# Later convolution steps in the mixer, and another order of the expert bodies in the loop's code

## What was changed

Three things change. VectorE does steps 21 to 24 instead of 21 to 28 ahead of the compressed softmax; steps 25 to 27 follow behind the softmax, where 29 and 30 stood, and the rounds of attention hold one step in each of rounds 0 to 3 and two in each of rounds 4 to 7, instead of one in each. The last step named, 39, has no operations. TensorE's idle matmuls ahead of the softmax (`keep_warm`) go from 24 to 14. In the expert loop of ScalarE, VectorE and TensorE the outer branch is turned round, so that the MIXED and TWO bodies come first in the code and the SMALL and ONE bodies behind them.

```diff
@@ ScalarE, and the same in VectorE and TensorE
-                with act.If(kind <= ONE):
+                with act.If(kind >= MIXED):
+                    with act.If(kind == MIXED):
+                        mixed(e, before)
+                    with act.Else():
+                        large(e, before, 2)
+                with act.Else():
                     with act.If(kind == SMALL):
                         small(e, before)
                     with act.Else():
                         large(e, before, 1)
-                with act.Else():
-                    with act.If(kind == MIXED):
-                        mixed(e, before)
-                    with act.Else():
-                        large(e, before, 2)
@@ VectorE
             split_lo(13)
-            conv_steps(21, 24)
-            conv_steps(24, 29)
+            conv_steps(21, 25)
             dve.wait_ge(kv_ps, 2)
...
             split_lo(14)
-            conv_steps(29, CONV_W)
+            conv_steps(25, 28)
             split_lo(15)
...
                 if m < 6:
                     att_scores(m + 2)
-                conv_steps(CONV_W + m, CONV_W + m + 1)
-                if m == LATE - 1:
+                conv_steps(28 + m + max(m - 4, 0), 29 + m + max(m - 3, 0))
+                if m == 7:
                     ch.wait()
                     v.tensor_copy(st[:, 61:62], yT[:, 2, 0:1]).then_inc(conv_vec, 1)
                 att_out(m)
@@ TensorE
             last.then_inc(sc_ps, 1)
-            keep_warm(24)
+            keep_warm(14)
             pe.wait_ge(pc_sb, 1)
```

More of the change, by code:

```diff
@@ L1558, in _ @@
                 enter(e, kind)
-                with dve.If(kind <= ONE):
+                with dve.If(kind >= MIXED):
+                    with dve.If(kind == MIXED):
+                        mixed(e, before)
+                    with dve.Else():
+                        large(e, before, 2)
+                with dve.Else():
                     with dve.If(kind == SMALL):
@@ L1563, in _ @@
                         large(e, before, 1)
[L1564 to L1568, removed]
             add_out(NE, comb_banks(1), range(4))
@@ L2238, in _ @@
                 after = pe.value_load(flag[0:1, bass.ds(e + 2, 1)], min_val=0, max_val=NONE)
-                with pe.If(kind <= ONE):
+                with pe.If(kind >= MIXED):
+                    with pe.If(kind == MIXED):
+                        mixed(e, before, after)
+                    with pe.Else():
+                        large(e, before, after, 2)
+                with pe.Else():
                     with pe.If(kind == SMALL):
@@ L2243, in _ @@
                         large(e, before, after, 1)
[L2244 to L2248, removed]
             before = pe.value_load(flag[0:1, NE:NE + 1], min_val=0, max_val=NONE)
```

## The program it belongs to

```python
# compressed branch: softmax over 15 blocks, masked, then zeroed by the mask
s_c = jnp.einsum('bghtd,bgnd->bghtn', q, kc) * scale
p_c = jnp.where(c_mask, masked_softmax(s_c, c_mask, -1), 0.0)
o_c = jnp.einsum('bghtn,bgnd->bghtd', p_c.astype(vc.dtype), vc)
...
# the other half of the mixer: 512 channels, 31 taps
c = a * jax.nn.sigmoid(b)
c = lax.conv_general_dilated(c, conv_w, window_strides=(1,), padding=[(CONV_WIDTH - 1, 0)],
                             dimension_numbers=('NWC', 'WIO', 'NWC'),
                             feature_group_count=CONV_CH) + conv_b
c = jax.nn.silu(layer_norm(c, conv_ln_g, conv_ln_b))
return jnp.concatenate([o_attn, c], axis=-1) @ w_out
...
# each expert: the rows that the router sends to it
return (jax.nn.silu(x @ w_gate) * (x @ w_up)) @ w_down
```

## Where the time went without the edit

| | |
|---|---|
| time, median of 3 runs | 1554.54 us (1551.28 to 1559.53) |
| profiled execution | 1555.07 us, span 1553.2 us |
| granted TensorE clock, mean | 0.964 |
| TensorE busy | 1387.3 us (89%) |
| VectorE busy | 1066.4 us (69%) |
| ScalarE busy | 862.8 us (56%) |
| chain that ended last | PE 65%, DVE 17%, ACT 9%, issue 4%, DMA 2% |
| DMA | 424.21 MB, mean 273 GB/s; the instruction queues 0.63 MB of it |

### One profiled run, no edit

The page is one execution under the profiler, slowest core; times in us unless marked ns, Lnnn a source line. Parts: engine busy times, 40 slices in busy tenths (PEclk is TensorE's granted clock), DMA queues, the critical chain, the costliest instruction groups (busy, mean ns, idle before and its releaser), DMA issues.

```text
span 1553.2 us, 21800 instructions
## 1 busy us (share of the span) xinstructions
PE 1387.3 (89%) x6825; PEld 984.2 (63%) x6826; DVE 1066.4 (69%) x1003; ACT 862.8 (56%) x885; POOL 229.1 (15%) x176
## 2 busy tenths in 40 slices
PE   8987899999898788679998888889999999888886
PEld 8976778888777544445665444446788788444442
DVE  4898455545574777267775776876888888876775
ACT  5335444434533565346665666665777677666663
POOL 0780000000000300020000500601500600600000
PEclk9987899999999799889999999999999999999999
DMA  9731135555408499747775999999999899999993
GB/s 322 245 108 55 50 128 189 189 189 189 137 27 299 134 389 396 273 142 256 257 262 194 330 396 393 395 397 391 395 379 340 316 374 350 339 393 396 393 394 125
DMA packets 200608, 424.21 MB, mean 273 GB/s; under 512 B 9886, under 2 KB 46962, under 8 KB 200562
## 3 DMA queue, kind: packets, MB, share of 16 engines
q1 hardware_dynamic: 195732, 419.57, 74.8%
q10 hardware_dynamic: 4830, 4.00, 0.8%
HBM read 422.49 MB, written 1.05 MB: 273 GB/s over the span
## 4 chain that ended last, share of the span: by engine, by line
PE 65%; DVE 17%; ACT 9%; issue 4%; DMA 2%; ACTq 1%; DVEq 1%; POOL 0%; SPq 0%; POOLq 0%
PE ps L1580 15%; PE ps L1582 14%; PE ps L1581 14%; DVE w_lo L1007 7%; PE ps L2027 5%; ACT w_hi L555 5%; PE ps L2028 4%; DVE raw L1077 2%; DMA raw<-in_moe_w_up 2%; PE ps L1985 2%; PE ps L2096 2%; PE ps L2147 2%; PE ps L2133 2%; ACT raw L853 1%; DVE w_lo L1001 1%
## 5 line engine op out<-in xcount | busy, mean ns | idle before, releaser
L1007 DVE TENSOR_TENSOR w_lo<-raw,w_hi 128x2048 fp32r<-128x2048 f32 x266 | 599.8, 2286 | 153.5 <-ACT w_hi L555 153.4
L555 ACT ACTIVATE w_hi<-raw 128x2048 fp32r x266 | 505.1, 1914 | 113.7 <-PE ps L1582 33.1
L1580 PE MATMUL ps<-w_hi,ra 128*128 128x512 f32 (+2 forms) x704 | 277.3, 394 | 20.5 <-issue 12.0
L2027 PE MATMUL ps<-w_hi,ra 128*128 128x512 f32 x490 | 209.2, 427 | 83.4 <-DVE w_lo L1007 81.4
L1581 PE MATMUL ps<-w_lo,ra 128*128 128x512 f32 (+2 forms) x704 | 269.9, 383 | 0.0
L1582 PE MATMUL ps<-w_hi,ra 128*128 128x512 f32 (+2 forms) x704 | 269.7, 383 | 0.0
L1001 DVE TENSOR_TENSOR w_lo<-raw,w_hi 128x2048 fp32r<-128x2048 f32 x62 | 142.8, 2307 | 94.3 <-ACT w_hi L550 94.1
L2027 PEld LDWEIGHTS ps<-w_hi,ra 128*128 128x128 f32 x490 | 94.0, 192 | 179.1 <-DVE w_lo L1007 143.5
L2028 PE MATMUL ps<-w_lo,ra 128*64 128x512 f32 x490 | 195.7, 399 | 0.0
L1580 PEld LDWEIGHTS ps<-w_hi,ra 128*128 128x128 f32 (+1 forms) x704 | 131.2, 186 | 70.0 <-issue 32.2
L550 ACT ACTIVATE w_hi<-raw 128x2048 fp32r<-128x2048 f32 x62 | 118.6, 1916 | 69.7 <-PE ps L1582 68.3
(11 more groups left out here) (276 smaller groups left out, 1677.3 us busy)
## 6 DMA issues: line engine op xcount, KB each, us to landing
raw<-in_moe_w_up SPq DMA_DIRECT2D x112, 1024.0 KB, 8.5
raw<-in_moe_w_gate SPq DMA_DIRECT2D x112, 1024.0 KB, 8.5
raw<-in_moe_w_down SPq DMA_DIRECT2D x112, 1024.0 KB, 9.6
raw<-in_ffn_w_gate SPq DMA_DIRECT2D x22, 512.0 KB, 4.0
raw<-in_ffn_w_up SPq DMA_DIRECT2D x22, 512.0 KB, 4.9
raw<-in_ffn_w_down SPq DMA_DIRECT2D x11, 1024.0 KB, 4.8
raw<-in_nsa_conv_w_in SPq DMA_DIRECT2D x9, 1024.0 KB, 11.9
raw<-in_gmlp_w_in SPq DMA_DIRECT2D x8, 1024.0 KB, 5.0
```

The costliest lines, as they stand in the source:

```text
L555: a.activation(w_hi[:, p % PARTS, :], moe_raw(e, p, b), ACT.Copy).then_inc(hi_done, n)
L1007: v.tensor_tensor(w_lo[:, p % PARTS, :], moe_raw(e, p, b), w_hi[:, p % PARTS, :].bitcast(F32), ALU.subtract).then_inc(lo_done, n)
L1580: t_.matmul(dst, lh, rh, start=start, stop=False)
L2027: t_.matmul(dst, both, rh, start=start, stop=False)
```

## Forecast, written ahead of the run

It took VectorE to set the mixer's pace and late-fetched code to hold up the second expert. Mixer 2.2 us plus 6.5 us at that expert minus 3 us elsewhere is about 5.7 us less: 1549 us, range 1540 to 1559 us.

## Timing with the edit

New time over old: 0.9942, so faster.

The kernel after takes 1545.91 us (median of 15 runs), against 1555.17 us before (15 runs): a ratio of 0.9942, 95% interval 0.993 to 0.9953, so 0.58% faster, some 9 us.

What follows compares the result with a forecast made beforehand.

Steps and rivals of the forecast that it cites:

- 3.5 us to the expert loop: Expert loop, code order: 6.5 us gained at the second expert, less 3 us paid at the first and third.
- Code of the MIXED body comes late at the second expert: Second expert, TensorE's first product: 11.97 us idle read as code fetch behind a far jump; most of 6.5 us should go.
- weight transfers filling the DMA engines: Second expert: code is fetched behind a far jump while weight transfers fill the DMA engines; 6.5 us on the chain.
- the first and third expert pay about 3 us back: First and third expert: SMALL body becomes the far one, each may pay part of a fetch; 3 us counted for both.
- its way to the other side: Expert loop: all five SMALL entries expose 2 to 4 us each, about 1562 us; slower by over 0.5% given 0.13.
- The ten idle matmuls do not count: TensorE ahead of the compressed softmax: the prediction has no term for fewer idle matmuls.
- The mixer gains 2.2 us: Mixer, VectorE: attention starts about 4.3 us earlier, later rounds give back about 2.1 us; about 2.2 us gained.

## Review

### Why the prediction came near, and where it was wrong

The forecast was 1549 us, 6 us less than before. Measured were 1545.91 us, 9 us less. It put 2.2 us down to the mixer and 3.5 us to the expert loop. The size is near, in part by luck: the new order, to which the forecast gave the 3.5 us, brings nothing by itself, and the ten idle matmuls, to which it gave nothing, decide whether there is a gain in the loop at all.

The main cause of the measured gain is where the loop's code lies in TensorE's program. With ten idle matmuls added to the kernel after right ahead of the expert loop, the whole gain was gone: 1557.76 us, a ratio of 1.0003 (0.9987 to 1.0019). The new order of the expert bodies together with ten idle matmuls fewer ahead of the loop, and nothing else, took 1549.25 us, a ratio of 0.9966 (0.9949 to 0.9983), so 0.34% or 5 us. The moved convolution steps alone, with TensorE's program unchanged, took 1551.39 us, a ratio of 0.9972 (0.9955 to 0.999), so 0.28% or 4 us. Together these are 0.62%, against 0.58% for the whole change. The two parts are about equal within their intervals, and they add up only for this place of the code.

Point by point:

- *Code of the MIXED body comes late at the second expert.* Right. TensorE was idle 11.97 us ahead of that expert's first product; in every profiled kernel with the old order the idle time was 11.97 to 12.06 us, and in every one with the new order 5.77 to 5.93 us. That it is code is read from this, from the loads below and from the effect of ten added or removed matmuls; no view names it. Turning the branch round on TensorE alone did the same as on all three engines (1553.57 and 1553.88 us). The second expert got 4.5 us shorter, where the forecast had 6.5. The 5.9 us that are left look like a wait for code too: the profile names VectorE's low part, but all that the first product waits for in the program was done at 634.89 us, 5.75 us before it started. The Trainium skill, in "Runtime: NRT & Kernel Launch", section "Instruction fetch mechanics", says that a taken branch whose target lies outside of the current window of two pages has to fetch the target's page by DMA before the engine goes on. The trace agrees in that loads of the instruction queue q8 stand beside the wait, four between 630 and 650 us before and two after.
- *That comes from weight transfers filling the DMA engines.* Not needed for such a wait, and open for this one. At the second expert the DMA engines were full before (a share of 1.03 from 635 to 640 us), so the transfers may have drawn that wait out; no run tells. But the longest wait of all, 14.35 us at the third expert with the moved steps, the old order and 14 idle matmuls, ran on while the DMA engines were nearly empty: from 845 to 855 us their share was 0.01, and TensorE did nothing until 852.29 us.
- *The order alone brings this gain, and the first and third expert pay about 3 us back.* This is the step that failed. The order alone took 1553.88 us, a ratio of 0.9994 (0.9978 to 1.001), no gain: the fourth expert, a SMALL one, then waited 6.46 us ahead of its first product, with three loads of q8 from 940 to 960 us. The forecast named a payment at SMALL experts as its way to the other side, but at all five, which no run showed. In the kernel after the first expert waits 5.38 us, where it had no wait, and got 1.9 us longer. The third, which the forecast also had paying, waits 3.52 us in place of 5.40 and got 2.2 us shorter. The fourth waits 0.33 us. So the payment of 3 us was 1.9 us at one expert and a gain at the other.
- *The ten idle matmuls do not count.* The forecast gave them no term, and that was the larger miss. They count by their place in TensorE's program. With the convolution steps moved and the old order, 24 idle matmuls gave 1551.39 us and 14 gave 1561.48 us; with ten put back far behind the softmax, right ahead of the expert loop, it was 1550.11 us. In the kernel after, the same ten put back there gave 1557.76 us in place of 1545.91. In the softmax's place they make no difference to the clock of the rounds behind (0.50 from 150 to 160 us with 14 or 24). Put back ahead of the loop they raise the clock there, from 0.84 to 0.91 in the kernel after (497 to 512 us), and its second expert starts 3.2 us earlier, yet the kernel takes 11.8 us longer; so the clock is not the cause. Neither the order nor the shorter run of matmuls is good by itself: 1553.88 and 1561.48 us (the latter with the moved steps). Only the pair is. The old order with 14 idle matmuls and the steps in their old places was not run.
- *The mixer gains 2.2 us.* Right as far as the traces show, but the moved steps are worth more than that in the whole kernel. Attention started 5.4 us earlier, where 4.3 were forecast; 0.9 us of that came from ahead of the changed operations, so the change itself gave 4.5. In the rounds of attention a term was left out, TensorE's clock: from 150 to 160 us it was 0.50 in all five profiled kernels with the moved steps and 0.90 to 1.00 in the four without. Even so the last output of attention came 2.7 us earlier on average over these kernels (165.90 to 167.48 us against 167.99 to 170.93), though only 0.5 us between the two kernels of the change. In time of the whole kernel the moved steps gave 0.28% with the old order and 24 idle matmuls, 0.27% with the old order, 14 of them and ten more ahead of the loop, and 0.24% with the new order and 14, about 4 us each. With the new order and the loop's code where 24 put it they gave nothing (1553.88 us without and 1557.76 us with them). The part of the 4 us behind the mixer was not isolated. Some of it lies in the first expert, which with the old order took 111.9 to 112.4 us with the moved steps and 114.2 us without; the three kernels with the moved steps and the old order reached the second expert 2.3 to 3.6 us earlier than the kernel before (620.76 to 622.14 us against 624.40).

The two profiled executions differ by 5.3 us, and the medians by 9.3; the rest of the difference is in executions without a trace.

### What to carry to other kernels

In a kernel whose loop branches between long bodies, look for TensorE's idle time put down to "issue" ahead of the first product behind a branch, and count the loads of the instruction queue there: 12 to 14 us stood behind one such place here. Ten idle matmuls, far away and cheap in themselves, moved the time by 10 us and more, so a change that adds or removes instructions ahead of such a loop must be timed with and without padding that puts the loop's code back in its place, before its own merit is judged. Otherwise a change can be thrown away as slower (the moved steps with 14 idle matmuls, ratio 1.0035) that gains 4 us with the code in another place. One padding is not enough either: with the new order of the bodies the same ten matmuls turned the gain of 9 us into none.

### What the runs showed of the hardware that was not expected

- The same program of TensorE waited differently in different executions. At the third expert the kernel before waited 5.40 us. The kernel with the moved convolution steps and 24 idle matmuls, with the very same TensorE program, waited 11.67 us in its profiled execution, which was the slowest of its 12 (1557.53 us, median 1551.39). The kernel after with ten idle matmuls put back ahead of the loop took 1547.38 to 1551.72 us in four of its runs and 1556.85 to 1559.33 us in the other eight.
- A wait for code is not always named "issue". The third expert's 5.40 us before are put down to VectorE, yet VectorE's low part had ended 0.9 us before TensorE's product started (842.38 us and 2.29 us long, against 845.60 us), and the program asks for an earlier low part only, which ended at 834.45 us.
- Whether loaded code is still there in the next round depends on where it lies. The third and the fourth expert, both SMALL, follow each other. Before, the fourth's first product waits 0.41 us, and q8 loads nothing from 875 to 1050 us. With the bodies in the new order and nothing else changed, the same product waits 6.46 us, with three loads. The Trainium skill, in "Runtime: NRT & Kernel Launch", section "Instruction fetch mechanics", gives TensorE 128 KiB for code, loaded in blocks of 16 KiB, as a FIFO. The loads agree with the block size (30 of them with 0.49 MB after). No run here measured how much code is held.
